# GpSimd takes over the low part of nine of eleven down-projection units in the three 256-row FFNs

## The edit

In the three FFNs of 256 rows, the low part of the down units of bodies 1 to 9 (units `s0 + 6 + 3j`, j = 0 to 8) is made by GpSimd, in a loop of nine turns of its own, with the same operation on the same buffers. It waits for `hi_done` of its unit and for `lo_done` of all units before. VectorE leaves these units out, and before the next up unit's low part it waits for `lo_done` of the unit that GpSimd makes, so that the counter goes up in order. Since body 1 has no such wait, the loop of VectorE starts one body later and one more body is written out ahead of it. GpSimd's loops stand between the DMA issues that it already does. The FFN of 512 rows keeps its low parts on VectorE.

```diff
@@ GpSimd's program @@
+            def split_down(name):
+
+                s = PHASE[name] + 6
+                with pool.Fori(0, 9) as j:
+                    pool.wait_ge(hi_done, j * 3 + s + 1)
+                    pool.wait_ge(lo_done, j * 3 + s)
+                    nc.gpsimd.tensor_tensor(W_LO[s % RING][:], RAW[PLACE[raw(s)]][:], W_HI[s % RING][:].bitcast(F32), ALU.subtract).then_inc(lo_done, 1)
...
             pool.dma_start(MOD[:], bada).then_inc(S("tables_in"), 16)
+            split_down("ffn1")
             pool.wait_ge(S("gate_sig"), 1)
             pool.dma_start(XC[:, 1], xin[1]).then_inc(S("ctx_in"), 16)
             pool.wait_ge(S("x_out1"), 8)
             pool.dma_start(ROPE[:], rope).then_inc(S("ret_tables"), 16)
+            split_down("ffn2")
             for d in range(MACS):
...
             pool.dma_start(EDGE[:], edge).then_inc(S("dft_in"), 16)
+            split_down("ffn4")
@@ VectorE's ffn, body(j, j0, i) @@
                     hidden(2 * i - 1, m, m - 2, j, j0)
+                    if halves == 1 and i >= 2:
+                        dve.wait_ge(lo_done, s + 2 if j is None else (j - j0) * 3 + s + 2)
                     split_lo(dve, s + 2, j, j0)
...
                     hidden(2 * i, m + 2, m + 10, j, j0)
                     if i == 10 and halves == 1:
                         gate_sum(2 * i + 1)
-                    split_lo(dve, s + 4, j, j0)
-
-                first = 1 + max(behind, default=0) if halves == 1 else 10
+                    if halves == 2 or i == 10:
+                        split_lo(dve, s + 4, j, j0)
+
+                first = 2 + max(behind, default=0) if halves == 1 else 10
```

## The computation

```python
D_FF = 2816
def swiglu(h, w1, w3, w2):
    return (jax.nn.silu(h @ w1) * (h @ w3)) @ w2

x = x + 0.5 * swiglu(rms_norm(x, ffn1_norm[l]), ffn1_w1[l], ffn1_w3[l], ffn1_w2[l])
...                                     # mixer of the first block
x = x + 0.5 * swiglu(rms_norm(x, ffn2_norm[l]), ffn2_w1[l], ffn2_w3[l], ffn2_w2[l])
# second block: its first FFN takes x and ctx with the same weights
x = x + 0.5 * g1x * swiglu_2(modulate(rmsnorm(x, norm_ffn1[l]), sh1x, sc1x), w13_ffn1[l], w2_ffn1[l])
ctx = ctx + 0.5 * g1c * swiglu_2(modulate(rmsnorm(ctx, norm_ffn1[l]), sh1c, sc1c), w13_ffn1[l], w2_ffn1[l])
...                                     # mixer of the second block
x = x + 0.5 * g3x * swiglu_2(...)       # last FFN
```

## The kernel as it stood

| what | us |
|---|---|
| median of 3 runs | 1671.08 (1670.66 to 1671.18) |
| the profiled execution, device time | 1670.09 |
| its span in the trace | 1668.3 |

### Its profile

The page is one execution under the profiler, slowest core; times in us unless marked ns, Lnnn a source line. Parts: engine busy times, 40 slices in busy tenths (PEclk is TensorE's granted clock), DMA queues, the critical chain, the costliest instruction groups (busy, mean ns, idle before and its releaser), DMA issues.

```text
span 1668.3 us, 30185 instructions
## 1 busy us (share of the span) xinstructions
PE 1646.7 (99%) x12220; PEld 1473.8 (88%) x12220; DVE 1181.9 (71%) x1813; ACT 686.0 (41%) x889; POOL 17.9 (1%) x37
## 2 busy tenths in 40 slices
PE   8999999999999999999999999999999999999998
PEld 7999888899899899988888887988889999999997
DVE  7777757564878878768887875942356866688877
ACT  5444456334454444421122222422346445454443
POOL 0000000000000000000000000000000000000000
PEclk9999999999999999999999999999999999999999
DMA  7545477222354545244455542322223355545451
GB/s 274 190 177 181 172 284 273 102 78 103 128 212 176 198 178 191 106 156 146 156 203 225 201 154 76 125 103 103 99 76 108 127 184 195 178 158 194 176 188 64
DMA packets 37831, 267.70 MB, mean 160 GB/s; under 512 B 4268, under 2 KB 4524, under 8 KB 5744
## 3 DMA queue, kind: packets, MB, share of 16 engines
q1 hardware_dynamic: 33552, 238.25, 39.3%
q0 software_dynamic: 4192, 28.19, 4.4%
HBM read 265.38 MB, written 1.05 MB: 160 GB/s over the span
## 4 chain that ended last, share of the span: by engine, by line
PE 65%; DVE 1%; ACT 1%; issue 0%; DVEq 0%; ACTq 0%
PE PS L414 14%; PE PS L415 14%; PE PS L420 9%; PE PS L624 7%; PE PS L644 4%; PE PS L626 4%; PE PS L792 2%; PE PS L790 2%; PE PS L791 2%; PE PS L1299 2%; PE PS L1284 1%; PE PS L1349 1%; PE PS L508 0%; PE PS L1318 0%; DVE NT L1856 0%
## 5 line engine op out<-in xcount | busy, mean ns | idle before, releaser
L408 DVE TENSOR_TENSOR W_LO<-RAW,W_HI 128x2048 fp32r<-128x2048 f32 x211 | 478.3, 2267 | 154.0 <-ACT W_HI L396 153.4
L396 ACT ACTIVATE W_HI<-RAW 128x2048 fp32r<-128x2048 f32 x209 | 398.8, 1910 | 341.1 <-PE PS L420 155.9
L414 PE MATMUL PS<-HS,W_HI 128*128 128x256 f32 (+1 forms) x1128 | 362.4, 324 | 2.2 <-ACT G L1580 0.8
L415 PE MATMUL PS<-HS,W_LO 128*128 128x256 f32 (+1 forms) x1128 | 356.6, 319 | 0.0
L624 PE MATMUL PS<-HS,W_HI 128*128 128x512 f32 x984 | 349.3, 399 | 0.8 <-DVE W_LO L408 0.8
L420 PE MATMUL PS<-HS,W_HI 128*128 128x256 f32 (+1 forms) x1048 | 337.0, 322 | 0.0
L626 PE MATMUL PS<-HS,W_LO 128*128 128x256 f32 x984 | 276.4, 281 | 0.0
L414 PEld LDWEIGHTS PS<-HS,W_HI 128*128 128x128 f32 x1128 | 214.4, 190 | 25.6 <-issue 8.6
L415 PEld LDWEIGHTS PS<-HS,W_LO 128*128 128x128 f32 x1128 | 214.6, 190 | 15.2
L624 PEld LDWEIGHTS PS<-HS,W_HI 128*128 128x128 f32 x984 | 185.0, 188 | 45.4 <-DVE W_LO L408 1.0
L414 PE MATMUL PS<-HID_HI,W_HI 128*128 128x256 f32 (+1 forms) x720 | 221.3, 308 | 1.9 <-DVE XC L1955 1.6
(11 more groups left out here) (401 smaller groups left out, 2112.5 us busy)
## 6 DMA issues: line engine op xcount, KB each, us to landing
RAW<-stream SPq DMA_DIRECT2D x225, 1024.0 KB, 4.8
LATE<-stream POOLq DMA_DIRECT2D x24, 1024.0 KB, 5.1
XC<-xin SPq DMA_DIRECT2D x2, 512.0 KB, 5.2
XC<-xin POOLq DMA_DIRECT2D x1, 1024.0 KB, 5.2
out<-NT SPq DMA_DIRECT2D x4, 256.0 KB, 2.4
CON<-consts POOLq DMA_DIRECT2D x1, 616.0 KB, 5.6
LW<-lora POOLq DMA_DIRECT2D x1, 512.0 KB, 5.8
DFT<-dft POOLq DMA_DIRECT2D x1, 266.0 KB, 3.0
```

The source lines that it names most:

```text
L396: nc.scalar.activation(W_HI[s % RING][:], RAW[PLACE[u]][:], ACT.Copy).then_inc(hi_done, 1)
L408: last = nc.vector.tensor_tensor(W_LO[s % RING][:, o], RAW[PLACE[u]][:, o], W_HI[s % RING][:, o].bitcast(F32), ALU.subtract)
L414: nc.tensor.matmul(acc, w_hi, x_hi, start=first, stop=False)
L415: return nc.tensor.matmul(acc, w_lo, x_hi, start=False, stop=last)
```

## A guess before measuring

The prediction took TensorE to bound the kernel where the change acts. From 1671.1 us it added 0 for FFN 1 and FFN 4 and 1 us for FFN 2, giving about 1672 us, range 1669.5 to 1680.

## On the chip

The kernel needs nearly the same time, 0.3% more.

The changed kernel takes 1675.49 us (median of 11 runs, 1673.48 to 1676.93); the kernel before, in runs beside it, 1670.05 us (11 runs, 1667.64 to 1672.08). The ratio is 1.003, with a 95% interval of 1.0022 to 1.0039: slower by about 5 us.

A forecast was written before the change was run, and what follows sets the result against it.

The forecast's parts named there:

- 62 us off VectorE: Three FFNs: nine subtractions of 2.29 us each leave VectorE, about 62 us, none on the path that sets the end.
- up to 6.1 us are free: FFN 1 and FFN 4: GpSimd's subtraction fits before TensorE needs HID_LO, even with PROD waiting; change 0.
- The fear that 27 bodies would stretch by 1.4 us each: All bodies: GpSimd takes about 7.5 us, holding VectorE throughout; about 38 us, to 1709 us; slower by over 0.2%: 0.30.
- the relief: FFN 2, first bodies: less VectorE work shortens TensorE's wait for XC additions, by at most 0.9 us.
- A hold of the scalings in FFN 2: First bodies: GpSimd's subtraction delays context-row scaling; next additions about 2 us later in up to four bodies, 2 to 8 us.
- the three outcomes: Whole kernel: faster by over 0.2% 0.04, within 0.2% 0.66, slower by over 0.2% 0.30.

## Looking back

### Why the prediction was right in its mechanism and short in one term

**The main cause of the measured loss.** GpSimd's subtraction lasts 4.6 us and reads two SBUF tiles; while it runs, an instruction of VectorE whose two tile inputs are both in SBUF is held. In bodies 1 to 4 of FFN 2 that instruction is one of the four that prepare the context rows: the group takes 6.0 us instead of 1.67, and what VectorE, ScalarE and then TensorE do next comes late. FFN 2, from its first to its last down product, grew from 166.45 to 171.39 us, FFN 1 and FFN 4 stayed at 165.06 to 165.07. With VectorE making the low parts of just those four bodies again, FFN 2 was back at 166.45 us and the kernel at the time of before (ratio 0.9998, 0.9989 to 1.0007). With memsets of 5.59 us in place of GpSimd's subtraction, the groups took 1.67 us and FFN 2 165.06 us. With the factors of two of the four groups moved to PSUM, those two groups took 1.65 us, the other two still 6.0, and FFN 2 168.16 us.

**TensorE bounds the FFNs, so 62 us off VectorE bring nothing there: right.** FFN 1 and FFN 4 took the same time to 0.01 us, TensorE busy for 166.00 of 166.00 us in FFN 1's loop, at the full granted clock.

**In FFN 1 and FFN 4 the GpSimd part fits even if it holds `PROD` up, because up to 6.1 us are free: right.** It took 4.6 us, `PROD` was indeed held (2.08 us in the row instead of 0.42), and 1.4 us were left between the end of `HID_LO` and the start of its down product. The fear that 27 bodies would stretch by 1.4 us each needed a subtraction of 7.5 us, a length that no row gave; none took over 4.64 us in any run, and it did not come true. The Trainium skill, GPSIMD Engine Reference, section 3.1, measures 4497 ns for a float32 addition of this size; here the subtraction into the rounded type took 4618 ns on average, 2.7% more.

**In FFN 2 the relief gives back at most 0.9 us: too small.** It was read from TensorE's waits for the `XC` additions. With memsets in the place of GpSimd's subtraction, FFN 2 fell from 166.45 to 165.06 us, so 1.39 us were there to be had. The waits view adds up only the gaps that it shows between matmuls. The third and fourth down products of FFN 2 were 0.6 and 0.8 us longer before the change than the others (6.33 and 6.56 instead of 5.76 us), and this sum, 1.4 us, is the loss that could come back.

**A hold of the scalings in FFN 2 costs 2 to 8 us, and 1 us was put into the sum as the mean of this and the relief: this is the term that was mis-sized.** The size of the case was right: 4.94 us, of which the steps from one down product to the next lost 0.2 to 1.8 us each. The weight was not. The sum treated as open whether the hold would come, and a part of that could be read from the trace of the kernel before: whether GpSimd's subtraction and the scalings meet. There VectorE was idle for the last 0.54 us before `W_HI` was there, then made the low part and only then began the context rows. Without that low part it begins them in the idle time, just ahead of GpSimd, and needs 1.67 us: the two meet in each of the four bodies, by the change itself (after it, the scalings began 0.75 us ahead of GpSimd). Only whether such a meeting means a hold had no row. The Trainium skill, SBUF — State Buffer, section "Who interferes with whom", says it: a VectorE instruction with two SBUF inputs contends with a GpSimd instruction that reads SBUF, not with one that only writes it. By the section "Summary: rules for kernel authors" of that page in the Trainium skill, the second of such two to issue is blocked until the first finishes. The traces agree on these points: 4.8 us for the one held scaling, 0.42 us for sums with a PSUM input beside the same GpSimd instruction, and 1.67 us for the four scalings beside memsets of 5.59 us. With the hold taken as given, the middle of the 2 to 8 us would have made the sum 1671.1 + 5, about 1676 us; 1675.49 was measured.

**The range of 1669.5 to 1680 us held the time; the likeliest of the three outcomes was taken to be no change by more than 0.2%, and the kernel became slower by 0.3%.** The prediction's 1672 us was 3.5 us too low for the reason above.

That the loss of 4.94 us in the trace and the 5 us of the ratio are the same is argued from their size. The stretch from the last down product of FFN 1 to the first of FFN 2, which no variant touches but for one added copy, took 303.7 to 306.2 us in the traces of the five kernels, so spans of single executions can't be compared more closely than that. The stretches inside FFN 1 and FFN 4 repeat to 0.01 us in them but for one: FFN 1 took 164.86 us where bodies 1 to 4 of FFN 2 were back on VectorE, and why is open.

### What to carry to other kernels

Work that is taken from VectorE to GpSimd isn't off VectorE's path if both read SBUF: count, for each instruction that GpSimd gets, which of VectorE's instructions with two SBUF inputs fall into its time, and give the first of them the rest of GpSimd's instruction as extra length. Where the engine that bounds the kernel leaves more slack than that (here 1.4 us were left of it), it costs nothing, but it brings nothing either; where the schedule is tight, move VectorE's second input to PSUM, or leave those bodies as they are. With the input moved, look for the next instruction with two SBUF inputs, which may be held instead: here `PROD` then took 2.2 us, and there was slack for it. To size a wait that may come back, compare the length of a stage with that of its undisturbed twin rather than add up the gaps.

### What the runs showed of the hardware

- A held instruction of VectorE counts as busy: 0.42 us became 2.08, and one scaling 4.8. VectorE's busy time fell by 2.8 us while 61.9 us of its subtractions were gone; a busy share alone would have shown no relief and no cause.
- For VectorE's instructions with two tile inputs the hold goes by the kind of operands on both sides. One SBUF and one PSUM input: no hold (1.65 us for four). GpSimd only writing, 1.8 us for each memset of 128 x 2048 floats: no hold on the same scalings with two SBUF inputs (1.67 us for four).
- A cast with one SBUF input took 0.57 to 0.86 us instead of 0.29 in 15 of 27 bodies with memsets on GpSimd, and ended 0.1 us after the second memset. That the memset held it is likely, not shown.
- GpSimd's own subtraction was not longer where VectorE worked beside it: 4594 to 4627 ns over all 27.
